# A decoder layer streamed through one core's SBUF: the forget gate's stage 16 places later, context sums on VectorE, and other first and last places

## The chip, the cores and the metric

The kernel runs on all 8 cores of one Trainium2 chip, the same program on each. Four groups of cores take 64 of the 256 tokens each; of the two cores of a group, each makes one half of the output's 2048 columns, and they exchange nothing. Time is device time in microseconds (us) of the slowest core, less is better. Three runs of the kernel before took 851.4, 854.75 and 865.9 us; the median is 854.75.

## The reference, cut to what matters

All numbers are fp32. D is 2048, 256 tokens, 256 memory tokens, one layer:

```
h      = rms(x) ;  proj = h @ w_in           # conv b, c, v; fox q, k, v; 8 forget logits; memory q; 3 gates
o_conv = (conv_b * causal_conv(conv_c * conv_v, conv_w)) @ w_conv_out
fq, fk = rms(fq), rms(fk) per head (8 heads of 128)
c      = cumsum(log_sigmoid(f_logit + b_f))
o_fox  = softmax(fq fk^T / sqrt(128) + c_q - c_k, causal) fv @ w_fox_out
o_mem  = the same without c and mask, 4 heads of 256, k and v from rms(mem) @ w_mem_kv
merged = sigmoid(gate) branches summed ;  x = x + merged @ w_out
out    = x + relu(rms(x) @ w_up)^2 @ w_down
```

## The kernel before, in words

The weights, some 270 MB per core, are read once, in 256 **places** (slots) of 1 MB: 128 partitions by four runs of 512 columns. Each place goes through the same steps. SP starts the transfer into a ring of six buffers (`raw`). ScalarE rounds it to fp32r (`whi`, two halves, L426). VectorE makes the rest `raw - whi` (`wlo`, two halves, L669). TensorE multiplies the tokens with both parts (L1028 to L1065), and a fp32 product so becomes two or three fp32r products. TensorE tells `used` after each half; SP may start place n when place n - 6 is used, ScalarE may convert n when n - 4 is used.

`SLOTS` names what each place holds. A light place has the core's own 64 tokens on one side (8 matmuls, or 12 for cc and cv). A **heavy** place (mk, mv: keys and values of the memory; fk, fv: those of x) has all 256 context tokens on one side and takes 24 matmuls. `stream_order()` spreads the 32 heavy places among the light ones, one every 3.7 places; `HEAVY_GAP` shifts the second half of them, those of x.

Everything else is put into the loop by place numbers that tables at the top work out. All engines run through the same places in order, and what stands at a place follows the split or the products of that place. So a wait on one engine holds up its later places. The steps that the change touches:

- **Context pieces.** The context (first `mem`, then `x`) comes in eight pieces of 512 KB through two buffers, `ctx_raw`. For piece j, at the places from `CTX_AT[j]` on: ScalarE squares it (L542) and rounds it with its gain (`context_hi`, L552), VectorE adds up the squares (`context_sums`, L698, L699) and makes the rest (`context_lo`, L707, into `parts`). SP reloads a buffer when `ctx_ready` says that `context_lo` of the piece before is done; that wait is in SP's row of transfers, so places behind it wait too. The squares are summed over partitions on TensorE at `MEM_SUM` and `X_SUM` (L1105).
- **The forget gate's stage**, at `F_SLOT`: TensorE multiplies the whole of x with the gate's 8 columns (L1188, 16 matmuls at `F_SLOT` and 16 at the next place); at +3 VectorE copies the rows (`f_rows`, L881) and TensorE turns them (L1197); at +5 VectorE makes the logits and their absolute values (L887 to L890, `abs_ready`); ScalarE takes exp at +7 and ln at +9; TensorE sums them at +9 and VectorE stores the result at +11 (`decay_ready`). The attention units of fox start behind it. `f_rows` lies in the buffer `key_sq`, so ScalarE waits for `abs_ready` before it squares the keys fk (L474).
- **First places.** The own tokens' squares are added up by one reduce and three copies (L918 to L921) behind place 0.
- **Last places.** The pieces in `FINE` (the first and the last six) come as four transfers of 256 KB and are converted in quarters (L422, L664). Behind the last one the group is evacuated (L475), turned (L1090), added to x (L828) and stored.

Of the kernel before, what the change touches and what calls it, by code (L numbers as in the profile page):

```python
# [22 lines left out]
P = 128  # L23
# [51 lines left out]
FIRST_HEAVY, HEAVY_STEP, HEAVY_GAP = 5, 3.7, 1.5  # L75
# [9 lines left out]
FINE = [0] + list(range(N - 6, N))  # L85
# [45 lines left out]
OWN_SUM, MEM_SUM, X_SUM = 1, CTX_AT[QUARTERS - 1] + 1, CTX_AT[-1] + 1  # L131
F_SLOT = X_SUM + 5
# [6 lines left out]
for g, (b, t) in enumerate(GROUPS):  # L139
    kind = ORDER[b][0]  # L140
    evac = END[b] + EVAC_LATER.get(ORDER[b], 3)
    if kind in ("mk", "fk"):
        evac = max(evac, (MEM_SUM if kind == "mk" else X_SUM) + 5)
    if g >= STAGES:
        evac = max(evac, TURN_AT[g - STAGES] + 2)
    turn = max(evac + (5 if b in KEYS else 1 if (b, t) in FD else 0), TAKE_AT[g - 2] if g >= 2 else 0, TURN_AT[-1] if g else 0)
    take = turn + TAKE_LATER.get(ORDER[b], 3)
    if g in NORMS:
        take = max(take, NORM_AT[-1] + 8 if NORM_AT else 0, F_SLOT + 12 if kind == "fq" else 0)
        NORM_AT.append(take)  # L150
    EVAC_AT.append(evac)
    TURN_AT.append(turn)
    TAKE_AT.append(take)
# [37 lines left out]
assert all(at + 2 < X_SUM or at > F_SLOT + 11 for at in NORM_AT)  # L191
# [14 lines left out]
B_HI, B_LO, B_SLOT = T, T + 32, 19  # L206

# [7 lines left out]
def build(nc, t_in, out):  # L215
    ctx = ExitStack()
    with ctx:
# [60 lines left out]
        f_rows, f_sum = key_sq[0:2 * FH, 0, 0:SEQ], key_sq[0:2 * FH, 0, SEQ:SEQ + FH]  # L278
        prob = sb("prob", [2 * T, SEQ])
        prob_t = sb("prob_t", [P, 4, T])  # L280
# [17 lines left out]
        q_gain = small(3)  # L298
        z, z_neg, z_abs, z_exp, nlf = (small(2 * FH) for _ in range(5))
# [30 lines left out]
        evacuated, folded, turned = sem("evacuated"), sem("folded"), sem("turned")  # L330
        act_took, dve_took = sem("act_took"), sem("dve_took")
# [42 lines left out]
        def _(sp):  # L374
            def load_context(j):
                which, q = divmod(j, QUARTERS)
                src = (mem_dram, x_dram)[which].rearrange("p (k m) -> p k m", k=KT)
                if j >= 2:

                    sp.wait_ge(ctx_ready, j - 1)  # L380
                sp.dma_start(ctx_raw[:, j % 2], src[:, PK * q:PK * (q + 1), :]).then_inc(ctx_landed[j % 2], 16)
# [22 lines left out]
            for j in range(OUT_COLS // COLS):  # L404

                sp.wait_ge(out_ready, j + 1)
                s = slice(CHUNKS * T * j, CHUNKS * T * (j + 1))
                sp.dma_start(out[:, s], out_sb[:].rearrange("p c m -> p (c m)")[:, s]).then_inc(stored, 16)
            sp.wait_ge(stored, 16 * (OUT_COLS // COLS))

        @block.scalar
        def _(act):
# [19 lines left out]
            def evacuate(i):  # L432
# [104 lines left out]
            def context_square(j):  # L537
                act.wait_ge(ctx_landed[j % 2], 16 * (j // 2 + 1))
# [5 lines left out]
            def context_hi(j):  # L544
                which, q = divmod(j, QUARTERS)
                if which:
# [56 lines left out]
            for n in range(LAST_SLOT + 1):  # L603
# [43 lines left out]
        def _(dve):  # L647
# [44 lines left out]
            def context_sums(j):  # L692
# [6 lines left out]
                dve.tensor_tensor(ss_part[:, j % QUARTERS, :], ctx_sq[:, 0], ctx_sq[:, 1], ALU.add).then_inc(ss_ready, 1)  # L699
# [81 lines left out]
            def take(g):  # L781
                b, _ = GROUPS[g]
                kind, c = ORDER[b]
                dve.wait_ge(turned, g + 1)
# [35 lines left out]
                if kind == "up":  # L820
# [5 lines left out]
                    dve.tensor_tensor(act_sq[:, c % 2], merge_tmp[:], merge_tmp[:], ALU.mult).then_inc(act_squared, 1)  # L826
                if kind == "down":
# [88 lines left out]
            def own_squares():  # L916
                dve.wait_ge(own_squared, 1)
                step(dve.tensor_reduce(ss_part[:, 1, 0:TH], own_tmp.rearrange("p k m -> p m k"), AX_X, ALU.add))  # L918
                dve.tensor_copy(ss_part[:, 1, TH:P], ss_part[:, 1, 0:P - TH])
                dve.tensor_copy(twice[:, 0], ss_part[:, 1, HALO:TH])  # L920
                dve.tensor_copy(twice[:, 1], ss_part[:, 1, HALO:TH]).then_inc(ss_ready, 1)  # L921

            for n in range(LAST_SLOT + 1):
                if n < N:
                    split_lo(n)
                if n == 0:
                    own_squares()
                if n == 2:
# [4 lines left out]
                if n == 1:  # L933
# [5 lines left out]
                if n == OWN_SUM + 3:  # L939
# [53 lines left out]
        def _(pe):  # L993
# [74 lines left out]
            def turn(g):  # L1068
# [12 lines left out]
                for c in range(CHUNKS):  # L1081
                    src = stage[:, g % STAGES, P * c:P * (c + 1)]
# [6 lines left out]
                    else:  # L1089
                        ins = pe.matmul(turn_bank(g)[:, T * c:T * (c + 1)], src, fold, start=True, stop=True)  # L1090
# [222 lines left out]
```

## Time and profile before

| | |
|---|---|
| runs before | 851.4, 854.75, 865.9 us (median 854.75) |
| profiled execution | 853.8 us; span of the slowest core (core 1) 852.2 us |
| spans of the 8 cores | 844.1 to 852.2 us |
| TensorE matmul / weight load busy | 737.7 (87%) / 536.6 us (63%) |
| VectorE / ScalarE busy | 719.9 (84%) / 635.0 us (75%) |
| read from HBM per core | 273.57 MB, 321 GB/s over the span |
| chain of waits, by engine | DMA 37%, TensorE 36%, VectorE 14%, issue 6%, ScalarE 5% |

The chain of waits alternates between a transfer and the three steps that follow it, so the table alone does not say which of them sets the pace in a given stretch. The slices, cut into windows, do: the DMA share is the mean busy share of the core's 16 DMA engines, GB/s what they moved, and a matmul's busy time overlaps that of the next one. A wait names the waiting engine and line, then what ended the wait.

### The profile page before, as it was taken

Reading aid. Unit: us, or ns where it says so; the run is one execution under the profiler, and the core shown is the slowest. Engines: PE = TensorE matmul, PEld = TensorE weight load, DVE = VectorE, ACT = ScalarE, POOL = GpSimd, SP = SyncE. Lnnn points to the kernel's source line nnn. Section 1 sums busy time; section 2 is a strip of 40 time slices with the busy share of each in tenths; the row PEclk is TensorE's granted clock in tenths of the full one; section 3 lists DMA queues with packets and bytes.
Section 4 is the critical chain, followed back from the end, with each engine's and each line's share of the span. In section 5 each row is a group of like instructions: output and inputs, shape, how many; then the busy total and the mean of one; then the engine's idle time right before and its main releaser. Section 6 shows DMA issues by size and latency. Waiting matters only on the chain.

```text
span 852.2 us, 11733 instructions; the slowest of 8 cores (844.1 to 852.2 us)
## 1 busy us (share of the span) xinstructions
PE 737.7 (87%) x3188; PEld 536.6 (63%) x3188; DVE 719.9 (84%) x853; ACT 635.0 (75%) x783; POOL 0.2 (0%) x4
## 2 busy tenths in 40 slices
PE   3799999999989999999998778878787787776787
PEld 2467686777768877877776655656555455454444
DVE  4878878899989599898878899899888888887786
ACT  3866777879988598898687776667677777766675
POOL 0000000000000000000000000000000000000000
PEclk9899999999999999999999899979999999999998
DMA  8999999999999899999999999999999999999995
GB/s 242 323 319 298 333 332 328 315 311 332 307 328 312 275 321 327 324 338 328 324 327 341 341 338 320 341 326 329 335 344 344 330 330 342 345 336 326 346 334 195
DMA packets 41903, 274.60 MB, mean 322 GB/s; under 512 B 4656, under 2 KB 5232, under 8 KB 9968
## 3 DMA queue, kind: packets, MB, share of 16 engines
q1 hardware_dynamic: 41840, 273.86, 97.1%
q8 instruction: 28, 0.46, 0.2%
q14 instruction: 35, 0.29, 0.1%
HBM read 273.57 MB, written 0.26 MB: 321 GB/s over the span
## 4 chain that ended last, share of the span: by engine, by line
DMA 37%; PE 36%; DVE 14%; issue 6%; ACT 5%; SPq 1%; DVEq 0%; ACTq 0%
DMA raw<-in_w 37%; PE bank L1064 9%; DVE wlo L669 9%; PE bank L1065 8%; PE bank L1028 5%; PE bank L1030 5%; PE bank L1029 5%; ACT whi L426 4%; DVE wlo L664 1%; PE bank L1090 1%; DVE parts L707 1%; PE bank L1035 1%; PE bank L1037 1%; PE bank L1036 1%; PE bank L1088 0%
## 5 line engine op out<-in xcount | busy, mean ns | idle before, releaser
L669 DVE TENSOR_TENSOR wlo<-raw,whi 128x1024 fp32r<-128x1024 f32 x498 | 583.9, 1220 | 87.3 <-ACT whi L426 83.6
L426 ACT ACTIVATE whi<-raw 128x1024 fp32r<-128x1024 f32 x498 | 498.1, 1052 | 177.0 <-DMA raw<-in_w 176.2
L1064 PE MATMUL bank<-whi,h_parts 128*128 128x512 f32 x256 | 111.6, 436 | 38.5 <-DVE wlo L669 38.1
L1064 PE MATMUL bank<-whi,own_parts 128*128 128x512 f32 x288 | 116.9, 406 | 3.7 <-DVE wlo L669 3.4
L1065 PE MATMUL bank<-wlo,own_parts 128*128 128x512 f32 x288 | 113.5, 394 | 0.0
L1028 PE MATMUL bank<-whi,parts 128*128 128x512 f32 x256 | 102.6, 401 | 10.1 <-DVE wlo L669 7.7
L1065 PE MATMUL bank<-wlo,h_parts 128*128 128x512 f32 x256 | 103.0, 402 | 0.0
L1030 PE MATMUL bank<-wlo,parts 128*128 128x512 f32 x256 | 100.4, 392 | 0.0
L1029 PE MATMUL bank<-whi,parts 128*128 128x512 f32 x256 | 100.4, 392 | 0.0
L1064 PEld LDWEIGHTS bank<-whi,h_parts 128*128 128x128 f32 x256 | 49.4, 193 | 80.8 <-issue 73.9
L1064 PE MATMUL bank<-whi,parts 128*128 128x512 f32 x128 | 56.3, 440 | 23.0 <-DVE wlo L669 20.4
L1064 PEld LDWEIGHTS bank<-whi,own_parts 128*128 128x128 f32 x288 | 54.0, 188 | 22.2 <-issue 10.9
L1028 PEld LDWEIGHTS bank<-whi,parts 128*128 128x128 f32 x256 | 48.4, 189 | 25.1 <-issue 14.9
L1065 PEld LDWEIGHTS bank<-wlo,own_parts 128*128 128x128 f32 x288 | 54.2, 188 | 11.0
L1064 PEld LDWEIGHTS bank<-whi,parts 128*128 128x128 f32 x128 | 24.4, 191 | 49.3 <-issue 46.5
L1030 PEld LDWEIGHTS bank<-wlo,parts 128*128 128x128 f32 x256 | 48.4, 189 | 10.5
L1029 PEld LDWEIGHTS bank<-whi,parts 128*128 128x128 f32 x256 | 48.5, 190 | 9.4
L1065 PEld LDWEIGHTS bank<-wlo,h_parts 128*128 128x128 f32 x256 | 49.8, 194 | 6.6
L1065 PE MATMUL bank<-wlo,parts 128*128 128x512 f32 x128 | 51.3, 400 | 0.0
L1035 PE MATMUL bank<-whi,own_lo 128*66 128x512 f32 x64 | 27.3, 427 | 15.9 <-DVE wlo L664 11.4
L1064 PE MATMUL bank<-whi,merged_parts 128*128 128x512 f32 x64 | 28.2, 441 | 10.0 <-DVE wlo L669 8.0
L1090 PEld LDWEIGHTS bank<-col,stage 128*128 128x128 f32 x208 | 29.2, 203 | 3.9 <-issue 1.4
(178 smaller groups left out, 702.4 us busy)
## 6 DMA issues: line engine op xcount, KB each, us to landing
raw<-in_w SPq DMA_DIRECT2D x249, 1024.0 KB, 11.8
raw<-in_w SPq DMA_DIRECT2D x28, 256.0 KB, 12.4
ctx_raw<-in_mem_t SPq DMA_DIRECT2D x4, 512.0 KB, 11.9
ctx_raw<-in_x_t SPq DMA_DIRECT2D x4, 512.0 KB, 9.1
own_raw<-in_own_t SPq DMA_DIRECT2D x1, 528.0 KB, 4.3
out<-out_sb SPq DMA_DIRECT2D x2, 128.0 KB, 5.4
col<-in_col SPq DMA_DIRECT2D x1, 203.0 KB, 2.5
late<-in_late SPq DMA_DIRECT2D x1, 128.0 KB, 10.6
```

The source lines that it names most:

```text
L426: act.activation(whi[:, n % HI_RING, s], raw[:, n % RING, s], ACT.Copy).then_inc(hi_ready, 1)
L664: dve.tensor_tensor(lo[:, s], src[:, s], hi[:, s].bitcast(F32), ALU.subtract).then_inc(fine_lo, 1)
L669: dve.tensor_tensor(lo[:, s], src[:, s], hi[:, s].bitcast(F32), ALU.subtract).then_inc(lo_ready, 1)
L707: ins = dve.scalar_tensor_tensor(ctx_parts[:, 1, k, :], ctx_raw[:, j % 2, kk, :], col[:, at:at + 1], ctx_parts[:, 0, k, :].bitcast(F32), A ...
L1028: pe.matmul(acc(b, t), ctx_parts[:, 1, k, s], hi[:, kk, :], start=first, stop=False)
L1029: pe.matmul(acc(b, t), ctx_parts[:, 0, k, s], hi[:, kk, :], start=False, stop=False)
L1030: ins = pe.matmul(acc(b, t), ctx_parts[:, 0, k, s], lo[:, kk, :], start=False, stop=last)
L1035: pe.matmul(dst, own_lo[:, k, :], hi[:, kk, :], start=first, stop=False)
L1036: pe.matmul(dst, own_parts[:, k, 0:TH], hi[:, kk, :], start=False, stop=False)
L1064: pe.matmul(acc(b, 0), lhs, hi[:, kk, :], start=first, stop=False)
L1065: ins = pe.matmul(acc(b, 0), lhs, lo[:, kk, :], start=False, stop=last)
L1090: ins = pe.matmul(turn_bank(g)[:, T * c:T * (c + 1)], src, fold, start=True, stop=True)
```

## The change

It changes table entries, the order of some steps, and a few instructions:

1. `F_SLOT` is `X_SUM + 20` instead of `X_SUM + 5`; with `X_SUM` at 69 instead of 68 the gate's stage begins at place 89 instead of 73. `f_rows` moves from `key_sq` to `prob`, `f_sum` to the small tile, and the keys' squares no longer wait for `abs_ready`. The first fox query norm is taken at place 80 instead of 85, the fox attention units one place later.
2. `HEAVY_GAP` is 2.5 instead of 1.5: each heavy place of x changes places with the light one behind it.
3. Context pieces: ScalarE rounds before it squares, VectorE makes the rest one place sooner and the sums one place later (for the first piece two). The sums of four pieces are added up on VectorE in one row of `ss_part`, and TensorE sums one row instead of four. SP waits for the squares as well before a reload.
4. First places: the reduce becomes halving adds, behind place 1; three small steps come later.
5. Last places: `FINE` is the first and the last place only. The last group is evacuated, turned, added and stored in two halves.

Cut to its core:

```diff
-FIRST_HEAVY, HEAVY_STEP, HEAVY_GAP = 5, 3.7, 1.5
+FIRST_HEAVY, HEAVY_STEP, HEAVY_GAP = 5, 3.7, 2.5
-FINE = [0] + list(range(N - 6, N))
+FINE = [0, N - 1]
-OWN_SUM, MEM_SUM, X_SUM = 1, CTX_AT[QUARTERS - 1] + 1, CTX_AT[-1] + 1
-F_SLOT = X_SUM + 5
+OWN_SUM, MEM_SUM, X_SUM = 1, CTX_AT[QUARTERS - 1] + 2, CTX_AT[-1] + 2
+F_SLOT = X_SUM + 20
-        take = max(take, NORM_AT[-1] + 8 if NORM_AT else 0, F_SLOT + 12 if kind == "fq" else 0)
+        take = max(take, NORM_AT[-1] + 8 if NORM_AT else 0, F_SLOT + 12 if ORDER[b] == ("fq", 1) else 0)
...
-        f_rows, f_sum = key_sq[0:2 * FH, 0, 0:SEQ], key_sq[0:2 * FH, 0, SEQ:SEQ + FH]
+        f_rows = prob[0:2 * FH]
...
                     sp.wait_ge(ctx_ready, j - 1)
+                    sp.wait_ge(ctx_squared, j - 1)
...
-            for j in range(OUT_COLS // COLS):
+            cuts = [CHUNKS * T * j for j in range(OUT_COLS // COLS)] + [OUT_CHUNKS * T - CHUNKS * T // 2, OUT_CHUNKS * T]
+            for j in range(len(cuts) - 1):
...
-                    if kind == "fk":
-
-                        act.wait_ge(abs_ready, 1)
                     act.activation(key_sq[:, t, :], acc(b, t), ACT.Square, scale=scale).then_inc(key_squared, 1)
+                if kind == "down" and g == LAST_GROUP:
+
+                    left, right = slice(0, COLS // 2), slice(COLS // 2, COLS)
+                    act.activation(dst[:, left], acc(b, t)[:, left], ACT.Copy).then_inc(evacuated, 1)
+                    act.activation(dst[:, right], acc(b, t)[:, right], ACT.Copy).then_inc(right_evacuated, 1)
+                    return
...
                     if n == at:
+                        context_hi(j)
                         context_square(j)
-                        context_hi(j)
...
-                dve.tensor_tensor(ss_part[:, j % QUARTERS, :], ctx_sq[:, 0], ctx_sq[:, 1], ALU.add).then_inc(ss_ready, 1)
+                total = ss_part[:, 0, :]
+                if j % QUARTERS == 0:
+                    dve.tensor_tensor(total, ctx_sq[:, 0], ctx_sq[:, 1], ALU.add).then_inc(ss_ready, 1)
+                else:
+                    step(dve.tensor_tensor(ctx_sq[:, 0], ctx_sq[:, 0], ctx_sq[:, 1], ALU.add))
+                    dve.tensor_tensor(total, total, ctx_sq[:, 0], ALU.add).then_inc(ss_ready, 1)
...
-                step(dve.tensor_reduce(ss_part[:, 1, 0:TH], own_tmp.rearrange("p k m -> p m k"), AX_X, ALU.add))
+                for k in (KT // 2, KT // 4, KT // 8):
+                    step(dve.tensor_tensor(own_tmp[:, 0:k], own_tmp[:, 0:k], own_tmp[:, k:2 * k], ALU.add))
+                step(dve.tensor_tensor(ss_part[:, 1, 0:TH], own_tmp[:, 0], own_tmp[:, 1], ALU.add))
...
-                if n == 0:
+                if n == OWN_SUM:
                     own_squares()
...
                     if n == at + 1:
+                        context_lo(j)
+                    if n == at + (2 if j else 3):
                         context_sums(j)
-                    if n == at + 2:
-                        context_lo(j)
...
-                    for q in range(QUARTERS):
-                        ins = pe.matmul(norm_bank[:, 2 * t:2 * t + 2], ss_part[:, q, P * t:P * (t + 1)],
-                                        ones[:, 0:2], start=q == 0, stop=q == QUARTERS - 1)
+                    ins = pe.matmul(norm_bank[:, 2 * t:2 * t + 2], ss_part[:, 0, P * t:P * (t + 1)], ones[:, 0:2],
+                                    start=True, stop=True)
```

VectorE behind places 58 and 59, where the piece j = 5 of the context is worked up; L669 (L680 in the changed kernel) is the split of a place in two halves, L707 (L723) makes the parts for which SP waits. Before:

```order
L669 TENSOR_TENSOR wlo<-raw,whi 128x1024 x2
L698 TENSOR_TENSOR ctx_sq<-ctx_sq 128x512
L699 TENSOR_TENSOR ss_part<-ctx_sq 128x256
L730 TENSOR_TENSOR norm_inv<-norm_inv,norm_sq 128x128
L737 SCALAR_TENSOR_TENSOR q_mem<-norm_raw,sm,norm_inv 128x2x64 x2
L669 TENSOR_TENSOR wlo<-raw,whi 128x1024 x2
L707 SCALAR_TENSOR_TENSOR parts<-ctx_raw,col,parts 128x256 x4
```

And in the changed kernel, the same places:

```order
L680 TENSOR_TENSOR wlo<-raw,whi 128x1024 x2
L723 SCALAR_TENSOR_TENSOR parts<-ctx_raw,col,parts 128x256 x4
L746 TENSOR_TENSOR norm_inv<-norm_inv,norm_sq 128x128
L753 SCALAR_TENSOR_TENSOR q_mem<-norm_raw,sm,norm_inv 128x2x64 x2
L680 TENSOR_TENSOR wlo<-raw,whi 128x1024 x2
L709 TENSOR_TENSOR ctx_sq<-ctx_sq 128x512
L714 TENSOR_TENSOR ctx_sq<-ctx_sq 128x256
L715 TENSOR_TENSOR ss_part<-ss_part,ctx_sq 128x256
```

The parts stand one split ahead of where they were, and the sums, with one more add, one split behind.

VectorE in the forget gate's stage: the copy of `f_rows` (L881, L910 in the changed kernel), which waits for TensorE's products, and the logits (L887, L916). Before, behind the splits of places 75 to 80:

```order
L669 TENSOR_TENSOR wlo<-raw,whi 128x1024 x4
L881 COPY key_sq<-bank 16x256
L669 TENSOR_TENSOR wlo<-raw,whi 128x1024 x2
L837 SCALAR_TENSOR_TENSOR stage<-bank,sm,stage 64x512
L669 TENSOR_TENSOR wlo<-raw,whi 128x1024 x2
L887 SCALAR_TENSOR_TENSOR sm<-bank,sm,col 128x8 x2
L889 TENSOR_SCALAR sm<-sm 128x16
L890 TENSOR_TENSOR sm<-sm 128x16
L669 TENSOR_TENSOR wlo<-raw,whi 128x1024 x4
```

In the changed kernel, behind the splits of places 88 to 96:

```order
L680 TENSOR_TENSOR wlo<-raw,whi 128x1024 x10
L910 COPY prob<-bank 16x256
L680 TENSOR_TENSOR wlo<-raw,whi 128x1024 x2
L866 SCALAR_TENSOR_TENSOR stage<-bank,sm,stage 64x512
L680 TENSOR_TENSOR wlo<-raw,whi 128x1024 x2
L916 SCALAR_TENSOR_TENSOR sm<-bank,sm,col 128x8 x2
L918 TENSOR_SCALAR sm<-sm 128x16
L919 TENSOR_TENSOR sm<-sm 128x16
L680 TENSOR_TENSOR wlo<-raw,whi 128x1024 x4
```

The stage itself is the same, with one split between its steps as before; it stands 16 places later, and its rows are in `prob`.

SP's transfers from the last but one reload of the context to the end. Before:

```order
L381 DMA ctx_raw<-in_x_t 128x1024
L390 DMA raw<-in_w 128x2048 x5
L381 DMA ctx_raw<-in_x_t 128x1024
L390 DMA raw<-in_w 128x2048 x186
L397 DMA raw<-in_w 128x512 x24
L408 DMA out<-out_sb 128x256 x2
```

In the changed kernel:

```order
L388 DMA ctx_raw<-in_x_t 128x1024
L397 DMA raw<-in_w 128x2048 x5
L388 DMA ctx_raw<-in_x_t 128x1024
L397 DMA raw<-in_w 128x2048 x191
L404 DMA raw<-in_w 128x512 x4
L416 DMA out<-out_sb 128x256
L416 DMA out<-out_sb 128x128 x2
```

Twenty of the 24 fine transfers at the end have become five whole ones, and the second store has become two.

## Rows read from the trace of the kernel before

**Rows 1.** The page: DMA share in 40 slices (tenths), and GB/s.

```profile
DMA  8999999999999899999999999999999999999995
GB/s 242 323 319 298 333 332 328 315 311 332 307 328 312 275 321 327 324 338 328 324 327 341 341 338 320 341 326 329 335 344 344 330 330 342 345 336 326 346 334 195
```

**Rows 2.** Windows of the span; the first line names the columns.

```profile
core 1: us, PE busy (x) PEld busy (x) DVE busy (x) ACT busy (x) POOL busy (x), PEclk, DMA share, GB/s
21.30:85.20 63.90, 56.62 (x248) 38.76 (x249) 51.70 (x68) 46.60 (x62) 0.00 (x0) 0.95 0.99 313
...
252.00:260.00 8.00, 8.00 (x48) 6.58 (x46) 6.49 (x9) 6.91 (x10) 0.00 (x0) 1.00 0.88 274
...
276.00:296.00 20.00, 20.00 (x105) 16.91 (x104) 12.62 (x16) 11.13 (x14) 0.00 (x0) 1.00 0.83 277
...
320.00:344.00 24.00, 24.00 (x110) 19.15 (x109) 21.95 (x25) 20.76 (x26) 0.00 (x0) 1.00 0.98 323
...
420.00:428.00 8.00, 8.00 (x37) 6.58 (x36) 6.71 (x8) 6.18 (x9) 0.00 (x0) 1.00 0.88 307
```

**Rows 3.** Waits of PE, 255 to 430 us: total, times, longest.

```profile
PE bank L1064 <- DVE wlo L669: 0.5, 1, 0.5
PE bank L1028 <- DVE wlo L669: 0.4, 1, 0.4
```

**Rows 4.** Waits of all engines, 255 to 310 us.

```profile
ACT key_sq L474 <- DVE sm L890: 6.1, 1, 6.1
DVE key_sq L881 <- PE bank L1188: 4.8, 1, 4.8
...
DVE sm L887 <- PE bank L1197: 2.2, 1, 2.2
```

**Rows 5.** Groups of PE by line: count, busy us, mean ns, idle before.

```profile
L1188 PE MATMUL bank<-parts,o_fox 128*128 128x256 f32 x32 | 4.1, 279 | 0.0
L1105 PE MATMUL bank<-ones,ss_part 128*128 128x2 f32 x32 | 3.7, 246 | 0.0
```

**Rows 6.** SP's waits from 215 to 230 us, and its timeline there.

```profile
SPq L380 <- DVE parts L707: 5.0, 1, 5.0
...
226.40 0.33 SPq L381 DMA_DIRECT2D ctx_raw<-in_x_t  x1
226.82 0.88 SPq L390 DMA_DIRECT2D raw<-in_w  x2
```

**Rows 7.** PE's waits from 205 to 255 us, and two windows there.

```profile
PE bank L1028 <- DVE wlo L669: 3.0, 2, 2.3
...
204.00:226.00 22.00, 20.33 (x90) 15.27 (x88) 21.23 (x33) 20.41 (x28) 0.00 (x0) 1.00 1.00 310
...
244.00:248.00 4.00, 3.21 (x8) 2.58 (x9) 3.90 (x4) 3.34 (x6) 0.00 (x0) 0.58 1.02 334
```

**Rows 8.** One group of DVE by line and shape.

```profile
L699 DVE TENSOR_TENSOR ss_part<-ctx_sq 128x256 f32<-128x256 f32 x8 | 3.4, 426 | 0.8
```

**Rows 9.** Windows at the end, columns as in rows 2.

```profile
780.00:820.00 40.00, 29.88 (x114) 18.82 (x114) 31.04 (x27) 26.94 (x29) 0.00 (x0) 1.00 1.00 347
822.00:834.00 12.00, 11.49 (x41) 6.08 (x39) 11.15 (x14) 9.31 (x13) 0.00 (x0) 1.00 1.01 286
```

**Rows 10.** Tile raw from 805 us: ns min/median/max, first and last start.

```profile
L422 ACT ACTIVATE whi<-raw x24: 629/632/635, 826.5 to 844.6; 128x512 fp32r<-128x512 f32 x24
L664 DVE TENSOR_TENSOR wlo<-raw,whi x24: 684/692/694, 827.6 to 845.6; 128x512 fp32r<-128x512 f32 x24
L426 ACT ACTIVATE whi<-raw x16: 1038/1053/1063, 804.2 to 825.1; 128x1024 fp32r<-128x1024 f32 x16
L669 DVE TENSOR_TENSOR wlo<-raw,whi x16: 1218/1222/1227, 805.3 to 826.4; 128x1024 fp32r<-128x1024 f32 x16
```

**Rows 11.** Timeline of the end: start, us, engine, line, operation.

```profile
847.33 0.60 ACT L475 ACTIVATE stage<-bank 128x512 f32<-128x512 f32 x1 [2.06 <-PE bank L1065]
...
848.17 1.34 PE L1090 MATMUL bank<-col,stage 128*128 128x64 f32 x8 [1.00 <-ACT stage L475]
849.62 0.43 DVE L828 TENSOR_TENSOR out_sb<-bank,x 128x256 f32<-128x256 f32 x1 [3.29 <-PE bank L1090]
```

More of the change, by code:

```diff
@@ L190 @@
     assert CTX_AT[q] + 2 <= SLOTS.index((("mk", 0), q)) and CTX_AT[QUARTERS + q] + 2 <= SLOTS.index((("fk", 0), q))
-assert all(at + 2 < X_SUM or at > F_SLOT + 11 for at in NORM_AT)
+assert all(at + 2 < X_SUM or X_SUM + 2 < at < F_SLOT - 2 or at > F_SLOT + 11 for at in NORM_AT)
 C_N1, C_NM, C_N2, C_CW = 0, KT, 2 * KT, 3 * KT
@@ L206 @@
 B_HI, B_LO, B_SLOT = T, T + 32, 19
+LAST_GROUP = len(GROUPS) - 1
 def taker(g):
@@ L298, in build @@
         q_gain = small(3)
+        f_sum = small(FH)[0:2 * FH]
         z, z_neg, z_abs, z_exp, nlf = (small(2 * FH) for _ in range(5))
@@ L330, in build @@
         evacuated, folded, turned = sem("evacuated"), sem("folded"), sem("turned")
+        right_evacuated, left_turned = sem("right_evacuated"), sem("left_turned")
         act_took, dve_took = sem("act_took"), sem("dve_took")
@@ L537, in context_square @@
             def context_square(j):
-                act.wait_ge(ctx_landed[j % 2], 16 * (j // 2 + 1))
                 if j:
@@ L545, in context_hi @@
                 which, q = divmod(j, QUARTERS)
+                act.wait_ge(ctx_landed[j % 2], 16 * (j // 2 + 1))
                 if which:
@@ L783, in take @@
                 kind, c = ORDER[b]
-                dve.wait_ge(turned, g + 1)
+                if g == LAST_GROUP:
+                    dve.wait_ge(left_turned, 1)
+                else:
+                    dve.wait_ge(turned, g + 1)
                 src = turn_bank(g)[:, 0:CHUNKS * T].rearrange("p (c m) -> p c m", c=CHUNKS)
@@ L826, in take @@
                     dve.tensor_tensor(act_sq[:, c % 2], merge_tmp[:], merge_tmp[:], ALU.mult).then_inc(act_squared, 1)
+                if kind == "down" and g == LAST_GROUP:
+                    mid = CHUNKS * c + CHUNKS // 2
+                    for part_of, half in ((slice(CHUNKS * c, mid), 0), (slice(mid, CHUNKS * (c + 1)), 1)):
+                        if half:
+                            dve.wait_ge(turned, g + 1)
+                            src = turn_bank(g + 1)[:, 0:CHUNKS * T].rearrange("p (c m) -> p c m", c=CHUNKS)
+                        ins = dve.tensor_tensor(out_sb[:, part_of, :], src[:, CHUNKS // 2 * half:CHUNKS // 2 * (half + 1)],
+                                                x2[:, part_of, :], ALU.add)
+                        ins.then_inc(out_ready, 1)
+                    return
                 if kind == "down":
@@ L925, in _ @@
                     split_lo(n)
-                if n == 0:
+                if n == OWN_SUM:
                     own_squares()
-                if n == 2:
+                if n == SLOTS.index((("cb", 0), 0)) - 4:
                     dve.wait_ge(own_ready, 2)
@@ L932, in _ @@
                                     ).then_inc(own_copied, 1)
-                if n == 1:
+                if n == SLOTS.index((("cb", 0), 0)) - 3:
                     step(dve.tensor_scalar(q_gain[:, 0:1], col[:, C_FQ:C_FQ + 1], float(P) ** -0.5, None, ALU.mult))
@@ L938, in _ @@
                     small_var(RMS_OWN)
-                if n == OWN_SUM + 3:
+                if n == OWN_SUM + 4:
                     small_inverse(RMS_OWN)
@@ L1081, in turn @@
                 for c in range(CHUNKS):
+                    if g == LAST_GROUP and c == CHUNKS // 2:
+                        ins.then_inc(left_turned, 1)
+                        pe.wait_ge(right_evacuated, 1)
+                        by_act, count = taker(g - 1)
+                        pe.wait_ge(act_took if by_act else dve_took, count)
                     src = stage[:, g % STAGES, P * c:P * (c + 1)]
@@ L1089, in turn @@
                     else:
-                        ins = pe.matmul(turn_bank(g)[:, T * c:T * (c + 1)], src, fold, start=True, stop=True)
+                        to = turn_bank(g + 1 if g == LAST_GROUP and c >= CHUNKS // 2 else g)
+                        ins = pe.matmul(to[:, T * c:T * (c + 1)], src, fold, start=True, stop=True)
                 ins.then_inc(turned, 1)
```

7 lines of the change are left out of this document (3 added, 4 removed).

## The prediction

> **What bounds the kernel now.** The page's slices come first [rows 1]: the DMA share stands at nine tenths or more nearly everywhere, so the stream of weights sets the pace, and the question is where it runs dry. The stream moves 347 GB/s at the end of the run [rows 9] and 277 in one stretch, 276 to 296 us [rows 2]. Windows laid where the digit falls below 9 give three dry places on this core: share 0.88 over 252 to 260, 0.83 over 276 to 296, 0.88 over 420 to 428 [rows 2]. Missing time: 0.12 x 8 = 1.0, 0.17 x 20 = 3.4 and 0.12 x 8 = 1.0 us, 5.4 in all.
>
> Next, who lets it run dry. SP issues place n when TensorE has used place n - 6. The waits of TensorE from 255 to 430 us are two, of 0.5 and 0.4 us [rows 3]: in that stretch it always has a converted piece in front of it, and the transfers wait for it. Its busy time equals the 20 and 8 us of the dry windows [rows 2]. So here the sum of TensorE's own work counts, and where in the order it lies.
>
> The waits of all engines between 255 and 310 us show the forget gate's stage from the other side [rows 4]: VectorE stands 4.8 us at the copy of f_rows for TensorE's products (L1188), then 2.2 us at L887; ScalarE stands 6.1 us before it may square the keys (L474), until L890 is done. TensorE waited for nobody meanwhile, so none of these 13 us is on the path; the stage's cost is TensorE's own 4.1 us (two halves of 16 matmuls) and its short work at L1197, put where it was late already [rows 5].
>
> **The change, part by part.** The profiled execution took 853.8 us (span 852.2); the median of the three runs is 854.75, 1.0 above. The sum goes against 853.8.
>
> *The gate's stage 16 places later, heavy pieces one later.* TensorE's work stays; its 4.1 us now come after place 89 instead of between places 73 and 76. Without them places 75 to 88 are used about 4 us sooner, which is more than the 3.4 us that the stream lacks, so that gap closes. Whether as much opens behind place 89 is not in the trace. From below: the whole 3.4 us move (no gain). From above: nothing reopens; between 320 and 344 us, where the stage will lie, the share is 0.98 [rows 2], so there is slack left. I take the upper end, since that row is nearer: -3.4. ScalarE's 6.1 us lose one of two reasons (key_sq is free), but exp still needs the same result one place later; off the path, 0.
>
> *Context pieces: parts before squares on ScalarE and VectorE.* SP stands 5.0 us between 215 and 230 us for VectorE's parts before it may reload ctx_raw; the transfer goes out at 226.40 us and the next piece of weights, which had to queue behind it, at 226.82 [rows 6]. In the new order parts come one place sooner, before the sums: the wait shrinks by about one place, and the second condition (squares done) is met before on ScalarE. That stall ends in a wait of TensorE of 2.3 us for the first heavy piece of x [rows 7]; right behind that wait the granted clock averages 0.58 from 244 to 248 us [rows 7], so for most of it the lower of its two levels (1.2 of 2.4 GHz). I count the 1.0 us at 252 to 260 as won: -1.0 (bounds 0 and 1.0 + 2.3).
>
> *Sums over quarters.* TensorE makes 4 instead of 16 small matmuls for each of two context sums: 32 took 3.7 us [rows 5], so 12 save 1.4 us, once within its full stretch. VectorE gets one add of 128x256 more for six of eight pieces, 0.43 us each [rows 8], 2.6 us in all; four pieces fall in a stretch where it is busy 21.2 of 22.0 us [rows 7], three of them with the new add, 1.3 us. Bounds: 0 (hidden behind TensorE's backlog) and +1.3; I take +0.4.
>
> *The dry place at 420.* The transfers arrive there 4.4 us sooner, TensorE by its 1.4 us and by what it no longer waits at 242 us (up to 2.3). So the gap, now 1.0, grows by between 4.4 - 3.7 = 0.7 and 4.4 - 1.4 = 3.0; the light piece that now stands ahead of each heavy one gives some of that back. I take +0.5 (bounds -1.0 and +3.0).
>
> *First places.* The reduce and three copies become four adds and two copies behind place 1, and the early reloads of ctx_raw come sooner as the late ones do. From 21 to 85 us the share is 0.99 [rows 2], so at most 0.6 us can come back. I take -0.3 (bounds -0.6 and +0.3 for an add that shows).
>
> *Last places.* Five of six pieces that were four transfers of 256 KB become one of 1 MB. Between 822 and 834 us, with fine pieces, the stream moves 286 GB/s against 347 in 780 to 820 [rows 9]: 12 x (1 - 286/347) = 2.1 us, five sixths are 1.7. On the other side, only the last piece is now converted in quarters. A whole one takes two ScalarE halves of 1.05 and VectorE halves of 1.22 [rows 10]: its second half is done 1.05 + 2 x 1.22 = 3.5 us after landing, and then four quarters of 0.69 follow, 6.3 us. The last quarter lands 3.0 us after the whole piece at 347 GB/s, 3.7 at 286 [rows 9], so VectorE ends 3.3 or 2.6 behind it; now it ends 845.6 + 0.7 - 844.6 = 1.7 behind the last quarter's start on ScalarE [rows 10]. That is +1.6 or +0.9; I take +1.6. The end itself, evacuation 0.60, turns 1.34, add 0.43 and the last store [rows 11], runs in two halves side by side: between 0 and 0.9, I take -0.5. Together -1.7 + 1.6 - 0.5 = -0.6.
>
> On splitting, the Trainium skill (Perfetto Trace Analysis, DMA Optimizations) says that splitting DMAs may let some start sooner and, where DMA engines are mostly idle, may end the whole sooner. By that rule the 1.7 us would not be won and the sum would stand at 851.1. The trace speaks against it here: the share is 1.01 with fine pieces [rows 9], so nothing is idle that a split could fill.
>
> Sum: 853.8 - 3.4 - 1.0 + 0.4 + 0.5 - 0.3 - 0.6 = **849.4 us**, 0.5% below the profiled execution.
>
> **The rivals.**
> - *The gap only moves* (0.2): the 3.4 us reopen behind place 89. For it: TensorE is at its limit through 344 us [rows 2], and work that is moved stays work. Against it: share 0.98 there. 849.4 + 3.4 = 852.8.
> - *All idle comes back* (0.2): also the 1.0 us at 420 (-1.0 instead of +0.5) and the tail at its good end (+0.9 for +1.6, -0.9 for -0.5). 849.4 - 1.5 - 1.1 = 846.8, and with the 2.3 us at the first heavy piece 844.5. The Trainium skill (Perfetto Trace Analysis, Identifying the Most-Contended Engine) judges TensorE's room by its LDWEIGHTS share instead of matmul busy time; in the 276 to 296 window that is 16.91 of 20, so by that rule there is room, and this rival is the one that it makes likelier. The waits [rows 3] speak against.
> - *Slower* (0.15): VectorE's two stalls of 4.8 and 2.2 us [rows 4] are covered now, the first by a heavy piece (place 76). At the new place the first has one as well (92), but the second has only light pieces (93 to 95) between TensorE and an empty queue of converted pieces. It decides when that cover, two light pieces of 8 matmuls, is shorter than the stall, the sums and the next conversion. If TensorE sees all 7.0 us: 849.4 + 7.0 = 856.4, above 853.8.
> - That the change does less than it says (context reload still blocked, as it now waits for squares too) leaves 1.0 us: 850.4, inside the forecast's own range.
>
> The forecast has 0.45, with its own range of 847 to 852. The range that holds 8 in 10 reaches from 843 (the second rival with its waits, the other bounds of first places and adds, 0.7, and some of the 3.4 us by which two of the three runs differ) to 857. A measurement here tells about 2%, some 17 us, from no change; no case gets there. I leave 0.04 on each side and 0.92 within.
>
> **What would show it.** The share between 276 and 296 us at 0.95 or more (first term), and that between 330 and 350 not below 0.93 (first rival). SP's wait for parts at 215 to 230 us under 2 us, TensorE's 2.3 us gone. L1105's groups at a quarter of their count. Near 425 us a gap between 1 and 2 us. The rate in the last 30 us without a dip below 300, and VectorE ending some 3 us behind the last landing. Wrong if TensorE shows waits for VectorE behind the stage, or if the time stays above 853.

## The result, and the profile after

The changed kernel takes 861.88 us (median of six runs, 859.72 to 864.22); 849.4 was forecast, with a range of 843 to 857. Against the kernel before the ratio is 1.0104 (95% interval 1.0065 to 1.0143): 1.0% slower, where 0.5% faster was expected. The profiled execution took 862.65 us, the span of its slowest core (core 6) is 861.1. In most executions on the chips used here one or more pairs of cores had a mean granted clock of some 0.95 or less and a span some 10 us longer, whatever the kernel; the ratios leave out the runs that this slows most (of the kernel before two are left here, 851.4 and 854.75 us), and the core means in the experiments are over pairs with 0.962 or more.

The page's slices of the changed kernel, to be laid beside [rows 1]:

```profile
DMA  8999599999999999899999999999999999999995
GB/s 231 324 327 318 211 304 341 315 325 326 331 332 314 315 336 292 285 332 319 324 320 338 341 340 325 349 314 318 343 341 338 320 340 347 337 328 339 341 341 193
```

The slice near 290 us that moved 275 GB/s moves 315 now. Two others have fallen: the fifth (86 to 108 us) from 333 to 211, and the 16th and 17th (323 to 366 us) from 327 and 324 to 292 and 285. Windows of the changed kernel, columns as in [rows 2]:

```profile
86.00:108.00 22.00, 13.92 (x57) 9.64 (x55) 15.07 (x22) 12.73 (x18) 0.00 (x0) 0.84 0.60 210
252.00:260.00 8.00, 7.64 (x27) 6.16 (x28) 7.74 (x9) 7.96 (x13) 0.00 (x0) 0.79 1.00 325
276.00:296.00 20.00, 20.00 (x96) 16.37 (x96) 16.64 (x20) 15.00 (x19) 0.00 (x0) 1.00 0.97 313
300.00:325.00 25.00, 21.69 (x96) 16.83 (x96) 21.97 (x29) 19.89 (x30) 0.00 (x0) 1.00 0.99 334
330.00:350.00 20.00, 20.00 (x109) 16.61 (x108) 14.26 (x14) 14.34 (x17) 0.00 (x0) 1.00 0.91 298
350.00:360.00 10.00, 10.00 (x47) 8.01 (x48) 9.01 (x14) 9.77 (x14) 0.00 (x0) 1.00 0.78 261
420.00:428.00 8.00, 8.00 (x41) 5.95 (x40) 5.75 (x8) 5.52 (x7) 0.00 (x0) 1.00 1.01 339
820.00:832.00 12.00, 9.22 (x34) 5.63 (x34) 9.49 (x10) 8.00 (x8) 0.00 (x0) 1.00 1.00 345
```

The kernel before, core 1, in four of these windows that the rows ahead do not have:

```profile
86.00:108.00 22.00, 21.51 (x97) 15.48 (x96) 17.68 (x24) 16.84 (x24) 0.00 (x0) 1.00 1.00 336
300.00:325.00 25.00, 24.81 (x112) 19.26 (x111) 24.22 (x31) 24.75 (x37) 0.00 (x0) 1.00 1.00 325
330.00:350.00 20.00, 20.00 (x92) 15.81 (x91) 18.01 (x22) 16.93 (x21) 0.00 (x0) 1.00 0.99 318
350.00:360.00 10.00, 10.00 (x45) 8.16 (x44) 8.01 (x13) 9.24 (x18) 0.00 (x0) 1.00 1.02 339
```

Three stretches matter. From 86 to 108 us the transfers lack 0.40 x 22 = 8.8 us; no step of the prediction is there. From 300 to 325 TensorE, busy 24.81 of 25 before, is busy 21.69. From 330 to 360 it is at its limit again, and the transfers wait for it, as they did at 276 to 296 before.

**The first stretch.** TensorE's waits between 80 and 115 us, on core 2 (the shortest wait of the eight cores) and core 7 (the longest):

```profile
PE bank L1058 <- ACT stage L486: 4.7, 1, 4.7
...
PE bank L1058 <- ACT stage L486: 9.9, 1, 9.9
```

L486 is ScalarE's evacuation of a finished group. Core 6's timeline around it (start, us, engine, line):

```profile
92.55 2.00 ACT L434 ACTIVATE whi<-raw 128x1024 fp32r<-128x1024 f32 x2 [5.39 <-DMA raw<-in_w]
...
95.74 0.69 ACT L479 ACTIVATE key_sq<-bank,sm 128x512 f32<-128x512 f32 x1
...
97.47 0.69 ACT L486 ACTIVATE stage<-bank,sm 128x512 f32<-128x512 f32 x1
98.04 2.96 ACT L434 ACTIVATE whi<-raw 128x1024 fp32r<-128x1024 f32 x3
...
98.52 0.76 PE L1058 MATMUL bank<-whi,parts 128*128 128x512 f32 x1 [8.08 <-ACT stage L486]
```

The steps hang together through one constant. The sums of context squares now come one place later, so `MEM_SUM` is 15 and not 14; and the table of evacuations sets the keys' one to `max(END + 3, MEM_SUM + 5)`. The first memory keys (`mk0`) are complete at place 16; they were evacuated at place 19 and are now at 20. But place 19 holds the first piece of the next keys (`mk1`), whose products go into the same banks of PSUM, the memory that takes TensorE's products. So TensorE waits at place 19 for ScalarE; ScalarE first converts place 20, and has waited 5.39 us for that piece to land. Meanwhile nothing is used, SP's ring of six stays full, and the transfers stop.

The wait is not the whole price. Windows of core 6 around it, columns as in [rows 2]:

```profile
92.00:96.00 4.00, 0.00 (x0) 0.00 (x0) 2.29 (x3) 3.42 (x5) 0.00 (x0) 0.93 1.00 354
96.00:98.00 2.00, 0.00 (x0) 0.00 (x0) 0.41 (x2) 2.00 (x4) 0.00 (x0) 0.50 0.83 315
100.00:102.00 2.00, 2.00 (x6) 1.58 (x5) 2.00 (x3) 1.94 (x3) 0.00 (x0) 0.50 0.21 86
104.00:106.00 2.00, 2.00 (x10) 1.57 (x9) 2.00 (x3) 0.46 (x1) 0.00 (x0) 1.00 0.00 0
```

While TensorE stands, its granted clock falls to 0.50, the lower of the two levels (1.2 of 2.4 GHz), and stays there until about 102 us: 6 matmuls are done in two microseconds instead of 10. From 90.5 us, when place 18 is used, to the use of place 19 pass 15.5 us; in the kernel before 5.5 (92.1 to 97.6 on its core 1).

**The second stretch.** VectorE there (start, us, engine, line), cut to what matters:

```profile
304.05 1.21 DVE L760 TENSOR_REDUCE sm<-key_sq 128x8 f32<-128x1024 f32 x1
...
312.31 2.36 DVE L680 TENSOR_TENSOR wlo<-raw,whi 128x1024 fp32r<-128x1024 f32 x2
314.58 1.75 DVE L741 RECIPROCAL norm_inv<-norm_sq 128x256 f32<-128x256 f32 x1
316.50 2.36 DVE L680 TENSOR_TENSOR wlo<-raw,whi 128x1024 fp32r<-128x1024 f32 x2 [0.17 <-ACT whi L434]
318.78 0.42 DVE L690 TENSOR_TENSOR norm_sq<-norm_inv 128x256 f32<-128x256 f32 x1
...
320.31 2.36 DVE L680 TENSOR_TENSOR wlo<-raw,whi 128x1024 fp32r<-128x1024 f32 x2 [0.17 <-DVE norm_sq L692]
```

The norm of the first fox queries, taken at place 85 before, is taken at 80 now, as it no longer stands behind the gate's stage. Its steps on VectorE (L741, L690 to L692) fall between the splits of places 84 to 87, right behind the sums and the inverse of the keys. The splits start 3.6 to 4.2 us apart there, while the light places that TensorE uses take 1.9 each.

### The profile page after: what moved, and what is told of

It is laid out like the page before. It is cut to its first block, busy times and chain, and to the rows that moved or that the text cites. A ratio compares the mean times of both kernels' runs of the same rounds, so it can differ in the third digit from the quotient of the medians.

```text
span 861.1 us, 11637 instructions; the slowest of 8 cores (849.5 to 861.1 us)
## 1 busy us (share of the span) xinstructions
PE 732.9 (85%) x3164; PEld 532.0 (62%) x3164; DVE 721.3 (84%) x852; ACT 633.0 (74%) x774; POOL 0.2 (0%) x4
## 4 chain that ended last, share of the span: by engine, by line
PE 40%; DMA 36%; DVE 12%; issue 5%; ACT 5%; SPq 1%; DVEq 0%; ACTq 0%
DMA raw<-in_w 36%; PE bank L1094 10%; PE bank L1095 9%; DVE wlo L680 8%; PE bank L1058 5%; PE bank L1060 5%; PE bank L1059 5%; ACT whi L434 4%; PE bank L1066 1%; PE bank L1067 1%; PE bank L1065 1%; PE bank L1127 1%; PE bank L1211 1%; PE bank L1124 1%; SPq L397 0%
## 5 line engine op out<-in xcount | busy, mean ns | idle before, releaser
L680 DVE TENSOR_TENSOR wlo<-raw,whi 128x1024 fp32r<-128x1024 f32 x508 | 596.3, 1220 | 100.0 <-ACT whi L434 96.3
L434 ACT ACTIVATE whi<-raw 128x1024 fp32r<-128x1024 f32 x508 | 507.9, 1052 | 190.3 <-DMA raw<-in_w 186.2
L1094 PE MATMUL bank<-whi,parts 128*128 128x512 f32 x128 | 55.0, 429 | 25.8 <-DVE wlo L680 25.5
L1065 PE MATMUL bank<-whi,own_lo 128*66 128x512 f32 x64 | 26.2, 409 | 19.7 <-DVE wlo L675 12.8
```

The source lines that it names most:

```text
L434: act.activation(whi[:, n % HI_RING, s], raw[:, n % RING, s], ACT.Copy).then_inc(hi_ready, 1)
L680: dve.tensor_tensor(lo[:, s], src[:, s], hi[:, s].bitcast(F32), ALU.subtract).then_inc(lo_ready, 1)
L1065: pe.matmul(dst, own_lo[:, k, :], hi[:, kk, :], start=first, stop=False)
L1094: pe.matmul(acc(b, 0), lhs, hi[:, kk, :], start=first, stop=False)
```

## Experiments

Beside the ratio of the times stands the mean span of the undisturbed cores over all runs, against the same mean of the kernel before on the same chip (± is the standard error over cores, taken as independent; with one value for each execution the differences change by 0.4 us at most, and the errors are 0.5 to 0.8, for the changed kernel 1.2). The kernel before has 854.6 ± 0.3 (202 cores) on the chip of the first four runs, 854.0 ± 0.3 (182) on that of the next four, 844.9 ± 0.3 (126) on the last. How many pairs of an execution are left out moves this mean little: with none, one and two it is 854.7, 854.3 and 854.7 on the first chip, 853.2, 853.9 and 855.1 on the second, 844.7, 844.9 and 844.6 on the last.

For e5, e6, e7, s1 and s2 the ratio lies above 1 where the core means are below the kernel before, for e6 and s2 with an interval that excludes 1. None of e6's 13 executions and one of s2's 12 had all their cores in the mean, so the ratio sets unlike executions against each other there. What is said below of differences of 1% and less rests on the core means and the landings.

The three columns on the right are times between landings, means of such cores in the profiled execution ("end" is the end of the span): place 24 to 32 (the first stretch), 64 to 122 (all heavy pieces of x), and 249 to the end; for the changed kernel's second row, e7, s2 and s3 they are over two cores only.

| kernel | ratio to before (95%) | cores against before, us | 24 to 32 | 64 to 122 | 249 to end |
|---|---|---|---|---|---|
| before | | | 26.6 | 187.8 | 28.9 |
| changed | 1.0104 (1.0065 to 1.0143) | | 32.0 | 190.9 | 26.6 |
| changed, again | 1.0144 (1.0090 to 1.0198) | +6.3 ± 0.8 | 32.5 | 189.6 | 27.0 |
| e1 sums earlier | 1.0052 (1.0000 to 1.0105) | +1.0 ± 0.6 | 25.7 | 191.5 | 26.4 |
| e2 before, keys later | 1.0076 (1.0027 to 1.0125) | +5.2 ± 0.5 | 31.6 | 187.4 | 28.8 |
| e3 gate back | 1.0056 (1.0016 to 1.0097) | +5.1 ± 0.6 | 32.2 | 187.8 | 26.3 |
| e4 before, gate later | 0.9995 (0.9921 to 1.0068) | -0.2 ± 0.6 | 25.6 | 188.0 | 27.9 |
| e5 e1, order back | 1.0038 (0.9994 to 1.0082) | -1.1 ± 0.7 | 25.3 | 188.0 | 26.3 |
| e6 e1, gate back | 1.0064 (1.0022 to 1.0106) | -2.5 ± 0.6 | 25.1 | 188.8 | 26.3 |
| e7 before, last places | 1.0035 (0.9958 to 1.0112) | -1.8 ± 0.6 | 27.3 | 188.5 | 26.6 |
| e8 e1, norm later | 0.9993 (0.9949 to 1.0037) | -2.3 ± 0.6 | 25.8 | 188.3 | 26.5 |
| s1 e8, heavy spread | 1.0036 (0.9983 to 1.0090) | -4.8 ± 0.5 | 25.4 | 185.4 | 26.6 |
| s2 s1, gate back | 1.0048 (1.0004 to 1.0092) | -4.8 ± 0.5 | 25.0 | 185.5 | 26.8 |
| s3 s1, spread more | none | -3.2 ± 0.6 | 24.1 | 185.4 | 26.2 |

**Memory sums one place earlier (e1).** The changed kernel with

```diff
-OWN_SUM, MEM_SUM, X_SUM = 1, CTX_AT[QUARTERS - 1] + 2, CTX_AT[-1] + 2
+OWN_SUM, MEM_SUM, X_SUM = 1, CTX_AT[QUARTERS - 1] + 1, CTX_AT[-1] + 2
-                    if n == at + (2 if j else 3):
+                    if n == at + (1 if j == QUARTERS - 1 else 2 if j else 3):
```

> The changed kernel with one thing put back: the sum over the fourth memory piece comes one place earlier on VectorE (place 14, behind its parts), so TensorE's sums, the inverse root and ScalarE's evacuation of the first memory keys stand at places 14, 18 and 19 again instead of 15, 19 and 20. Theory 1 (the late evacuation is the loss): TensorE's wait at the first product of place 19, 4.7 to 9.9 us over the cores in the changed kernel, goes to under 1 us, the transfer share between 86 and 108 us goes from 0.6 to 0.97 or more, and the time is 853 to 857 us, 5 to 9 below the changed kernel. Theory 2 (the gate's stage at place 89 is the loss, and the early dry place is made up later): the time stays at 859 to 863 though that wait is gone.

Its core 5, TensorE's longest wait between 80 and 115 us, and the window:

```profile
PE bank L1058 <- DVE wlo L680: 1.6, 2, 1.0
```

```profile
86.00:108.00 22.00, 21.04 (x95) 15.76 (x94) 18.07 (x25) 17.40 (x24) 0.00 (x0) 1.00 1.00 339
```

The wait for the evacuation is gone (what is left of it is 0.7 us or less on each core), the clock stays at 1.00, the share at 1.00, and the cores come to within 1.0 us of the kernel before, where the changed kernel is 6.3 behind (measured on another chip, each against the kernel before on its own). The ratios alone don't tell the two apart: their intervals, 1.0000 to 1.0105 and 1.0065 to 1.0143, overlap.

**The kernel before with the keys later (e2).**

```diff
-        evac = max(evac, (MEM_SUM if kind == "mk" else X_SUM) + 5)
+        evac = max(evac, MEM_SUM + 6 if kind == "mk" else X_SUM + 5)
```

> The kernel before with one thing added: ScalarE evacuates the first memory keys behind place 20 instead of 19; the gate's stage, context work, heavy places and last places stay as they were. Theory 1: the wait of 5 to 10 us and the dry place near 100 us appear here too, and the time is 5 to 8 us above the kernel before, 858 to 863. Theory 2: TensorE waits, but the time stays within 2 us of the kernel before.

Core 5 of this kernel, the wait and two windows:

```profile
PE bank L1028 <- ACT stage L475: 3.3, 1, 3.3
```

```profile
86.00:108.00 22.00, 18.71 (x72) 13.10 (x72) 14.55 (x19) 12.95 (x17) 0.00 (x0) 0.84 0.71 239
98.00:102.00 4.00, 4.00 (x11) 3.03 (x11) 3.65 (x5) 2.97 (x4) 0.00 (x0) 0.50 0.65 248
```

One number in a table makes the same wait, the same halved clock and the same dry place, and costs 5.2 us. The wait is shorter than expected (3.3 us here, 1.8 to 5.2 on the six cores that have one), yet place 19 is used 11.9 us after place 18 instead of 5.5: of the 6.4 us lost, nearly half comes from matmuls at the lower clock. Theory 1, that the late evacuation is the loss, stands.

**The gate's stage back (e3), and moved alone (e4).** e3 is the changed kernel with `F_SLOT = X_SUM + 5` and the old rule for the norms; e4 is the kernel before with

```diff
-F_SLOT = X_SUM + 5
+F_SLOT = X_SUM + 21
-        f_rows, f_sum = key_sq[0:2 * FH, 0, 0:SEQ], key_sq[0:2 * FH, 0, SEQ:SEQ + FH]
+        f_rows = prob[0:2 * FH]
...
-                    if kind == "fk":
-                        act.wait_ge(abs_ready, 1)
```

and the changed rule for the norms.

> The changed kernel with the forget gate's stage back at 5 places behind the context sums (place 74 instead of 89), with the second gate heads' norms again behind it; everything else as changed. Theory 1: the dry stretch only moves from 320 to 360 us back to 276 to 310 us, and the time stays within 2 us of the changed kernel, 860 to 864. Theory 2: the time falls to 856 or below, and a dry stretch at 276 to 310 us costs less than the one at 320 to 360 us.

> The kernel before with the forget gate's stage alone moved, to place 89 as in the changed kernel (its row copy in the buffer prob, so that the key evacuation no longer waits for the gate's logarithm). Theory 1: the dry 3.4 us at 276 to 296 us go and come back behind place 89, and the time is within 2 us of the kernel before, 852 to 856. Theory 2: 857 or more. What the prediction said of this term: 3.4 us below the kernel before, 850 to 851.

Core 5 of e4:

```profile
276.00:296.00 20.00, 20.00 (x91) 16.11 (x90) 15.14 (x15) 16.38 (x20) 0.00 (x0) 1.00 0.98 321
330.00:350.00 20.00, 20.00 (x105) 16.38 (x104) 15.40 (x20) 15.53 (x20) 0.00 (x0) 1.00 0.84 295
```

The 0.83 of [rows 2] has become 0.98, and 0.84 stands where the stage is now. The time does not change (-0.2 ± 0.6): the gap only moves. e3 keeps the loss of the late evacuation (TensorE waits 7.2 to 8.8 us on its eight cores) and is 5.1 ± 0.6 us behind the kernel before, so the stage's place isn't what made the change slow by itself. But e3 needs 187.8 us from place 64 to 122 and the changed kernel 190.9 (189.6 the second time): with the stage and the norm moved in the company of the other edits that stretch takes 2 to 3 us more, alone nothing. That led to the next two runs.

**What starves TensorE at 300 to 325 us (e5, e8).** Both are e1 with one edit more: `HEAVY_GAP = 1.5` (e5), and the first fox norm at `F_SLOT - 3`, place 86 (e8).

> The changed kernel with the memory sums one place earlier (as in the run on sums) and the heavy pieces of x where they were before (one place earlier each); the gate's stage stays at place 89. Theory A (the new order of pieces starves TensorE at 312 to 328 us: the key blocks' scaling, turn and ScalarE's evacuation behind that turn now fall between places 84 and 88): TensorE is busy 24 of 25 us or more from 300 to 325 us instead of 22.3, its clock stays at 1.00 there, and the mean span of the undisturbed cores is 2 to 4 us below that of the run on sums. Theory B (the gate heads' norm, taken at place 80 instead of 85, crowds VectorE there): it stays as it was, within 1 us, since the norm still comes at place 81. Against the kernel before: A 1 to 3 us faster, B the same.

> The changed kernel with the memory sums one place earlier, and the norm of the first gate heads' queries taken at place 86 instead of 80, so that VectorE's six small steps of it come at places 90 to 92 instead of 84 to 86; order of pieces and gate's stage as changed. Theory A (order of pieces): still 22 to 23 of 25 us busy on TensorE from 300 to 325 us, and within 1 us of the run on sums. Theory B (crowded VectorE): 24 or more, and 2 to 4 us below that run.

The same window of core 5 in e1 and in e8, and of core 4 in e5:

```profile
300.00:325.00 25.00, 21.98 (x98) 16.98 (x97) 23.75 (x34) 19.93 (x29) 0.00 (x0) 1.00 0.95 322
```

```profile
300.00:325.00 25.00, 24.89 (x122) 19.68 (x120) 22.82 (x27) 22.43 (x32) 0.00 (x0) 1.00 1.00 335
```

```profile
300.00:325.00 25.00, 23.68 (x108) 18.50 (x108) 22.91 (x33) 21.16 (x31) 0.00 (x0) 1.00 1.00 332
```

The other cores agree: over the eight, TensorE is busy 21.98 to 22.29 of 25 us in e1, 24.45 to 24.91 in e8 and 23.44 to 24.64 in e5. Each edit alone fills the hole, e8 wholly, e5 in the main, and each brings places 64 to 122 from 191.5 us back to 188. So neither theory alone holds: the norm at 80 is harmless in the old order (e4 has it at 81), and the new order is harmless with a later norm. Together they put the keys' and the norm's steps of VectorE, and the keys' scaling on ScalarE (2.44 us at L545, from 313.04 us), between the same few splits; that the jam consists of these steps is read from the timeline, while the runs show only that either edit ends it. In core means the later norm is worth 3.3 ± 0.8 us and the old order 2.2 ± 0.8 (e8 and e5 against e1, each against the kernel before on its chip).

**What is left of the change (e6), and the last places alone (e7).** e6 is e1 with the gate's stage back; e7 is the kernel before with the changed `FINE` and the split last group.

> The changed kernel with both undone: the memory sums one place earlier and the gate's stage back at place 74. What is left of the change are the order of the heavy pieces, the context work, the first and the last places. If the late evacuation and the crowding behind the moved stage are all that costs, the last places' gain shows: 2 us below the kernel before in mean core span (1 to 3). If the rest of the change costs too (the extra adds, parts ahead of squares), it is the same as the kernel before or slower.

> The kernel before with the last places alone as changed: five of the six last pieces in one transfer each, the last group's output in two halves. The prediction said -0.6 us (1.7 won by larger transfers, 1.6 lost by the later conversion, 0.5 won at the end). The stages of the traces say that 2.3 us were won from the landing of place 249 to the end (28.9 us before, 26.6 after, means of eight cores). By the first the mean core span is 0 to 1 us below the kernel before, by the second 2 to 2.5 us.

Core 4 of the kernel before and of e7, the last whole window of each:

```profile
820.00:832.00 12.00, 10.08 (x33) 4.75 (x31) 9.17 (x15) 7.79 (x13) 0.00 (x0) 1.00 0.97 290
```

```profile
820.00:832.00 12.00, 9.00 (x33) 5.38 (x32) 9.26 (x8) 7.08 (x8) 0.00 (x0) 1.00 1.01 339
```

The last places win 1.8 ± 0.6 us; the landings say 2.3, on two cores of e7 as on the eight of the changed kernel. That is nearer to the 2 to 2.5 that was read from the landings than to the 0 to 1 by the prediction's sum. Transfers of 1 MB run at 339 GB/s where those of 256 KB ran at 290. The Trainium skill (Perfetto Trace Analysis, DMA Optimizations) says in the same list that larger transfers use HBM better and that splitting may let a task end sooner where the DMA engines are generally idle; here, with a share of 0.97, the first rule is the one that the trace bears out. e6 is 0.7 ± 0.8 us below e7: context work, first places and the order of pieces are together worth little or nothing. So is the stage's place once the jam is gone: e8 and e6 differ by 0.2 ± 0.8 us.

**A better version (s1, s2, s3), and the changed kernel once more.** If TensorE's sum between places 64 and 122 is the limit, only a longer stretch or less work helps. s1 is e8 with the heavy pieces of x spread from place 64 (was 66) to 122:

```diff
-        due = FIRST_HEAVY + HEAVY_STEP * done + (HEAVY_GAP if done >= len(HEAVY_BLOCKS) * KT // PK // 2 else 0)
+        half = len(HEAVY_BLOCKS) * KT // PK // 2
+        due = FIRST_HEAVY + 3.7 * min(done, half) + (3.87 * (done - half) if done >= half else 0)
```

s2 is s1 with the gate's stage at place 74; s3 has steps 3.5 and 3.9 with a gap of 2.5.

> The changed kernel itself, on the same chip as the next three, so that its loss is measured against the kernel before by the mean span of the undisturbed cores. From the runs so far: late evacuation +5.2, crowding behind place 84 +3, last places -1.8, the rest -0.7, together +5 to +7 us against the kernel before. If the late evacuation alone explained it, +3 to +4.

> The changed kernel with the memory sums one place earlier, the norm of the first gate heads at place 86, and the 16 heavy pieces of x spread from place 64 to 122 instead of 66 to 122. TensorE is at its limit from 330 to 430 us in every version, so that the sum of its work between places 64 and 122 (188 us in all versions, where the transfers alone would take 58 x 3.13 = 181) decides. If that holds, each place more with a light piece between gives back about 1.2 us (3.1 of transfer less 1.9 of work): 2 us below the run with the later norm, 4 us below the kernel before. If the stretch is bound by the converted pieces instead, no difference to the run with the later norm, 2 us below the kernel before.

> As the run before it in this row, but with the gate's stage back at place 74. If the stage's place is worth nothing by itself (as the run of the kernel before with the stage alone moved says), the same time within 1 us; if the later place helps once TensorE is not starved behind it, 1 to 3 us more.

> As the run with the spread heavy pieces, but the first 16 heavy pieces (memory) are also drawn together, every 3.5 places instead of 3.7, and those of x stand from place 63 to 122, the gate's stage at place 87. If TensorE's sum between places 64 and 122 decides, another 1 us less; if the memory part then runs dry (TensorE has 5 us of waits between 20 and 85 us and 3 between 108 and 160), 1 to 3 us more than the run with the spread pieces.

The changed kernel is 6.3 ± 0.8 us behind the kernel before on this chip, inside the 5 to 7 that were expected. s1 needs 185.4 us for places 64 to 122, 2.9 less than e8 and 2.0 less than the shortest without the spread, and its cores are 4.8 ± 0.5 us, 0.6%, below the kernel before; s2 is the same, so the gate's stage is worth nothing at either place here too; s3 needs as long for that stretch, where 1 us less was expected, and its cores are 1.6 ± 0.7 us behind s1's. So spacing the heavy pieces of x further apart helped once, and that TensorE's sum sets the limit there is a reading that s1 fits and s3 does not confirm. The one execution of s1 with all cores in the mean took 846.72 us, that of s2 846.41, of s3 847.56 and of the changed kernel 856.58, the six such of the kernel before 847.28 to 853.71. By the ratio of the times no gain is shown: 1.0036 (0.9983 to 1.0090), as nearly all of s1's runs had a disturbed pair. That s1 beats both kernels so rests on the core means.

## Why the prediction was wrong, point by point

- **A step that was not there: the memory sums' place.** The prediction followed the sums being one place later on VectorE only as far as the adds, and put TensorE's wait at place 19 at nothing without naming it. `MEM_SUM` moved with it, and from it the evacuation of `mk0`, which had no place to spare: place 19 wants its banks. e2 prices it at 5.2 ± 0.5 us, e1 takes it away. Added to the forecast's -4.4 us, it alone turns the sign.
- **The gate's stage, -3.4.** The gap at 276 to 296 us closed as announced (0.83 to 0.97), but reopened behind place 89 (0.91 at 330 to 350 us, where 0.93 or more was asked for, and 0.78 at 350 to 360; 0.09 x 20 + 0.22 x 10 = 4.0 us are missing there, where the shares were 0.99 and 1.02 before): the rival "the gap only moves" was right, and e4 measures 0. The wrong step was to read the share of 0.98 at 320 to 344 us as room. In that same row TensorE is busy 24.00 of 24 [rows 2]: the transfers just kept pace. The Trainium skill (Perfetto Trace Analysis, Identifying the Most-Contended Engine) judges TensorE's room by the useful work against its peak and by the busy share of weight loads. Of the two only the second is read here: it was 16.38 of 20 us in e4's window with a DMA share of 0.84, so it left room that the transfers did not find, and the waits were the better guide.
- **The norm at place 80, costed at nothing.** Named in the change and left without a term. With the new order of pieces it costs 3.3 ± 0.8 us by e8; undoing the order instead gives back 2.2 ± 0.8 (e5).
- **Context pieces, -1.0.** SP's waits for parts between 200 and 262 us fell from 10.9 us, the 5.0 of [rows 6] among them, to 2.1, the longest 1.4 (under 2 was announced for the one), but a wait of TensorE of 2.3 us stayed and with it the slow clock (0.79 at 252 to 260 us). The share there did go to 1.00. All that e6 has beyond e7, this term among it, is worth -0.7 ± 0.8 us.
- **Sums on VectorE, +0.4.** TensorE's small matmuls fell to a quarter (8 of 1.0 us for 32 of 3.7). The new adds have no price that these runs tell from zero.
- **The dry place at 420, +0.5.** It vanished (1.01) and nothing opened near 425: the transfers came there 10 us later, not 4.4 sooner.
- **First places, -0.3.** No run separates them; to the landing of place 24 the changed kernel took 1.1 us longer, in one execution of each.
- **Last places, -0.6.** Right in mechanism, too small: -2.3 in the landings, -1.8 ± 0.6 in e7. In means of eight cores, 18.15 us pass from the landing of place 249 to that of the last instead of 21.32; VectorE ends 3.17 us behind that instead of 1.81; and from there to the end it is 5.25 instead of 5.76. So the conversion (+1.4, taken as +1.6) and the end (-0.5) came out as forecast, and the term that was mis-sized is the transfers': they are worth 3.2 us, not 1.7.
- **The rival "slower"** named VectorE's waits in the gate's stage. They came (2.6 and 2.2 us, at L910 and L916), and TensorE, busy 20.00 of 20 behind the stage, saw none of them. The kernel was slower for another reason.

The sum as measured in core means: late evacuation +5.2, crowded splits +3.3, gate's stage 0, last places -1.8, the rest -0.7: +6.0 against +6.3 ± 0.8. That it closes so well is in part luck, as the terms do not simply add. By the same sum e3 would be 5.2 - 1.8 - 0.7 = 2.7 us behind the kernel before, and it is 5.1 ± 0.6: the late evacuation costs 7.6 ± 0.8 us between e6 and e3, but 5.2 in the kernel before (e2) and between e1 and the changed kernel; and between e3 and the changed kernel the moved stage and the jam cost 1.2 ± 1.0, not 3.3. The waits at place 19 are longer in e3 than in e2 (7.2 to 8.8 us against 1.8 to 5.2); why, no run here shows.

## What to carry to other kernels

When a constant moves, list everything that is derived from it and ask of each step whether it had a place to spare; the first consumer of a shared PSUM bank is the one to look at. A gap in the transfers while the engine behind them is busy without a break was only moved by moving work (e4); less work there, or a longer stretch as in s1, is what to try. And work that leaves one engine's jam can land its followers in another's: look at which small steps lose their old predecessor.

## What the hardware showed that was not expected

A wait of TensorE can cost more than its length, where the granted clock falls with it. In e2's core 5 a wait of 3.3 us was followed by a granted clock of 0.50 until some 103 us, and the place took 6.4 us more; in the changed kernel's core 6 a wait of 8.1 us cost 10.0. On e2's core 2 the wait was 1.8 us, the clock stayed at 1.00, and the place took 2.0 us more (7.5 instead of 5.5).
